# A matrix-vector product inside a matmul stream: units loaded two tiles ahead, four array quarters per visit, column sums by transposes

## The chip, the cores and the metric

The kernel runs on one core of one Trainium2 chip. The metric is the time of one execution in device microseconds (us); lower is better. Three runs of the kernel before took 2824.03, 2825.85 and 2832.98 us; their median is 2825.85 us.

## What is computed

The reference is two transformer-like blocks on 256 tokens of width 2048 (and 256 context tokens), in float32. Every layer begins with a modulation: a vector of 2048 conditioning values, passed through SiLU, is multiplied by a matrix of 2048 x 6144 and gives shift, scale and gate for the 2048 features. Cut to what matters:

```python
c_act = jax.nn.silu(c)
shift, scale, gate = jnp.split(c_act @ w_ada[l] + b_ada[l], 3, axis=-1)
h = rms_norm(x, norm_w[l]) * (1.0 + scale[:, None, :]) + shift[:, None, :]
...
x = x + gate[:, None, :] * y
```

There are four such layers. In the first two a second vector (that of the context) goes through the same matrix. A block below is 256 of the 6144 outputs; a layer has 24 blocks, and a block's weights are 2048 x 256 floats, 2 MB.

## The kernel before, in words

**Tiles of the large products.** All large matrix products are cut into 343 tiles, numbered q through the whole program: 49 for each of two input projections (phases `ac_in` and `ax_in`, tiles 0 to 97), 16 each for two output projections (`ac_out`, `ax_out`, tiles 98 to 129), and so on. A tile is 128 output features: SyncE (SP) loads its 1 MB of weights into one of four slots of `ring` (`load`, L729), ScalarE rounds it to the upper half of a two-term float32 form (`upper`, L861), VectorE subtracts to get the lower half (`lower`, L1476), and TensorE runs 16 x 3 matmuls (`part_of_tile`, L2390) in two halves of 24. SP may load tile Q once tile Q-4 is done (`tile_done`). ScalarE and VectorE prepare tile q+2 while TensorE works on q. Between the halves of a tile, and at fixed slots of a phase, other work is put into TensorE's stream: the attention heads of the first layer (lines L2463 to L2532, from tile 12 of each phase on, a head every four tiles), and the modulation.

**The first 16 blocks** of modulation are done ahead of tile 0 (L2328 to L2340), from whole 2 MB loads.

**The next 24 blocks, called gemv here, are the subject.** A block's weights come in eight units of 256 KB (two k-tiles of 128 rows x 256 columns), loaded by `load_gemv` (L713) into three buffers that lie where some constants of later phases go. TensorE's `gemv_units` (L2351) multiplies each k-tile with a stationary slice of `act_all` of 128 x 32 (three columns of it are real vectors) and accumulates in the PSUM bank `A[3]`; k-tile k goes to output partitions 32*(k%4) onward, that is, to one of four column quarters of the array, so that four partial sums of a block arise in four groups of 32 partitions. `gemv_units_by` (L101) sets the rate: eight units in 11/3 tiles, so two or three a tile, with TensorE's use from tile 8 to tile 95. Units that SP loads behind the weights of tile Q are used in the middle of tile Q-2; a unit's load waits until the unit three before it is used (`gemv_used`).

When a block is complete, ScalarE copies the bank to a row tile (`gemv_rows_out`, L908), and in the middle of the next tile TensorE adds the four groups and turns rows into columns by two matmuls against a 128 x 3 constant (`grouped_columns`, L2321, L2324), into the free half of the result bank of the tile before. VectorE adds the bias and stores (`mod_event`, L1514; `mod_store`, L1448, L1456 to L1461). The first half of the tile after waits for that store (`gemv_out`, L2399).

**The other 56 blocks** (28 pairs) are multiplied by GpSimd (POOL): `load_pool` (L720) brings units of 512 KB into two buffers, one a tile from tile 8 to tile 97, and POOL does four instructions for each (L829 twice, L834 or L836 and L837). When a pair is complete, TensorE transposes it in the middle of some tile (`MOD_COLS_AT`, L126 to L135; L2388), and waits there for POOL if it isn't done. The table keeps clear of the tiles in `GEMV_COLS_AT`.

**Other transfers there.** In tiles 2 to 9 ScalarE issues a store of the input, 512 KB a tile (L1016). An attention head's weights (L757, L758) are 0.9 MB.

**SP's order** is that of `load`: weights of tile Q, the gemv units, the POOL unit, and every fourth tile the two weights of an attention head (L757, L758). SP issues in order: what stands behind a waiting load waits too.

## Time and profile before

| | |
|---|---|
| median of three runs | 2825.85 us |
| the profiled execution's own time | 2830.09 us |
| its span, first to last instruction | 2828.3 us |
| TensorE busy | 2692.7 us, 95% of the span |
| granted TensorE clock, mean | 0.971 |
| VectorE, ScalarE, GpSimd busy | 58%, 43%, 59% |
| tiles 0 to 97 | 124.79 to about 976 us |
| gemv matmuls | 178.4 to 963.4 us |

Busy times are of the one profiled execution. Matmuls overlap: a line of the timeline shows the start and length of a row of instructions of one source line, and the next may begin before it ends; what counts is the distance of starts. A TensorE record of a float32 matmul counts twice (two passes), so a gemv k-tile is two records and a unit is four: "x8" is two units, "x12" three. The large products are in a rounded form and count once. In brackets stands the idle time before the row and what ended it.

### The profile page before, as it was taken

To read this page: it belongs to the slowest core of one execution; us is meant where nothing else is said; L and a number is where in the kernel's file an instruction comes from. 1 tells how busy PE (TensorE), PEld (TensorE's weight loads), DVE (VectorE), ACT (ScalarE), POOL (GpSimd) and SP (SyncE) were. 2 spreads that over 40 slices of the span, in tenths; PEclk is the share of its full clock that TensorE was granted. 3 is DMA by queue.
4 is the path that set the end of the run, shared out by engine and by line. 5 is a ranking of instruction groups with operands and counts; after the bars stand their busy time and mean duration, and the time that the engine had idled before them with its cause. 6 is when DMAs were issued, how large, how long until landed. Compare 5 with 4: busy or idle time off the path is not lost.

```text
span 2828.3 us, 49288 instructions
## 1 busy us (share of the span) xinstructions
PE 2692.7 (95%) x21319; PEld 2453.7 (87%) x21319; DVE 1639.2 (58%) x1891; ACT 1204.9 (43%) x1422; POOL 1657.9 (59%) x875
## 2 busy tenths in 40 slices
PE   5799999999999999999999969999999899999999
PEld 3489989878889899989999958999889889998799
DVE  2343444553444657777676655764676557656763
ACT  1233444333333434353577354633454446434452
POOL 0057777997778798998555803064578440456530
PEclk8699999999999999999999979999999999999999
DMA  9999998998887997777555836665567656655565
GB/s 337 287 308 267 264 265 252 278 293 244 241 245 229 271 272 226 222 219 206 164 160 155 233 91 179 177 167 142 178 180 212 194 164 165 172 142 164 171 183 154
DMA packets 842264, 599.09 MB, mean 212 GB/s; under 512 B 22070, under 2 KB 764864, under 8 KB 841536
## 3 DMA queue, kind: packets, MB, share of 16 engines
q1 hardware_dynamic: 838224, 582.83, 71.4%
q10 hardware_dynamic: 3824, 13.11, 1.2%
q8 instruction: 169, 2.77, 0.4%
q14 instruction: 47, 0.39, 0.0%
HBM read 589.46 MB, written 6.29 MB: 211 GB/s over the span
## 4 chain that ended last, share of the span: by engine, by line
PE 77%; POOL 7%; DVE 6%; DMA 6%; ACT 2%; SPq 1%; issue 1%; DVEq 0%; POOLq 0%; ACTq 0%
PE G L2407 52%; PE G L2426 5%; POOL ring L829 4%; DMA ring<-in_w_mod_dram 3%; PE A L2364 2%; POOL mod_rows L837 2%; DMA const<-in_w_mod_dram 2%; DVE ring_r L1481 1%; POOL ring L836 1%; PE A L2491 1%; DMA ring<-in_w_ada_dram 1%; PE A L2497 1%; PE A L2494 1%; PE A L2675 1%; PE G L2513 1%
## 5 line engine op out<-in xcount | busy, mean ns | idle before, releaser
L829 POOL TENSOR_SCALAR ring<-ring,act_in 128x512 f32<-128x512 f32 x448 | 956.3, 2145 | 1022.7 <-DMA ring<-in_w_ada_dram 793.7
L2407 PE MATMUL G<-H_r,ring_r 128*128 128x256 f32 x9008 | 1495.7, 286 | 32.2 <-DVE S_r L1470 19.5
L2407 PEld LDWEIGHTS G<-H_r,ring_r 128*128 128x128 f32 x9008 | 1307.5, 191 | 57.9 <-issue 40.2
L1481 DVE TENSOR_TENSOR ring_r<-ring,ring_r 128x2048 fp32r<-128x2048 f32 x346 | 827.3, 2393 | 279.6 <-ACT ring_r L870 278.4
L870 ACT ACTIVATE ring_r<-ring 128x2048 fp32r<-128x2048 f32 x346 | 661.8, 1913 | 372.9 <-PE G L2407 87.9
L2407 PE MATMUL G<-M_r,ring_r 128*128 128x256 f32 x4464 | 769.0, 283 | 0.0
L2407 PEld LDWEIGHTS G<-M_r,ring_r 128*128 128x128 f32 x4464 | 630.9, 189 | 9.6 <-issue 9.0
L2407 PE MATMUL G<-S_r,ring_r 128*128 128x256 f32 x1536 | 437.1, 285 | 0.0
L837 POOL TENSOR_TENSOR mod_rows<-mod_rows,ring 128x512 f32<-128x512 f32 x196 | 337.6, 1722 | 15.4
L836 POOL TENSOR_TENSOR ring<-ring 128x512 f32<-128x512 f32 x196 | 316.9, 1617 | 16.4
L2407 PEld LDWEIGHTS G<-S_r,ring_r 128*128 128x128 f32 x1536 | 295.5, 192 | 0.1
L2426 PE MATMUL G<-ring_r,H_r 128*128 128x512 f32 x512 | 177.1, 416 | 6.3 <-DVE M L2194 6.3
L883 ACT ACTIVATE S<-G 128x256 f32<-128x256 f32 (+1 forms) x106 | 40.6, 383 | 225.5 <-PE G L2407 225.3
L2426 PEld LDWEIGHTS G<-ring_r,H_r 128*128 128x128 f32 x512 | 98.2, 192 | 35.4 <-DVE M L2194 8.0
L1524 DVE TENSOR_REDUCE small<-G 128x2 f32<-128x256 f32 x46 | 19.5, 425 | 136.8 <-PE G L2388 136.8
L2364 PE MATMUL A<-const,act_in 128*32 128x256 f32 x768 | 71.7, 392 | 13.4 <-DMA const<-in_w_mod_dram 12.1
L1703 DVE SCALAR_TENSOR_TENSOR X<-G,mod,X 128x256 f32<-128x256 f32 x80 | 38.5, 481 | 74.8 <-PE G L2407 74.3
L883 ACT ACTIVATE M<-G 128x256 f32<-128x256 f32 x72 | 27.6, 384 | 125.5 <-PE G L2407 125.5
L2426 PE MATMUL G<-ring_r,S_r 128*128 128x512 f32 x192 | 77.5, 404 | 0.0
L2334 PE MATMUL G<-ring,act_in 128*32 128x256 f32 x512 | 49.3, 551 | 17.7 <-DMA ring<-in_w_mod_dram 17.7
L883 ACT ACT_TABLE_LOAD x43 | 55.2, 1283 | 20.4 <-PE G L2407 19.8
L1600 DVE TENSOR_REDUCE small<-G 128x1 f32<-128x256 f32 (+1 forms) x32 | 17.7, 555 | 66.9 <-PE G L2517 66.9
(447 smaller groups left out, 2632.8 us busy)
## 6 DMA issues: line engine op xcount, KB each, us to landing
ring<-in_w_in_dram SPq DMA_DIRECT2D x120, 1024.0 KB, 5.7
ring<-in_a_w_in_dram SPq DMA_DIRECT2D x98, 1024.0 KB, 6.8
ring<-in_w_ada_dram SPq DMA_DIRECT2D x192, 512.0 KB, 6.3
const<-in_w_mod_dram SPq DMA_DIRECT2D x192, 256.0 KB, 5.4
ring<-in_c_w_in_dram SPq DMA_DIRECT2D x48, 1024.0 KB, 5.8
ring<-in_w_mod_dram SPq DMA_DIRECT2D x16, 2048.0 KB, 18.0
ring<-in_a_w_out_dram SPq DMA_DIRECT2D x32, 1024.0 KB, 6.2
ring<-in_w_out_dram SPq DMA_DIRECT2D x32, 1024.0 KB, 5.9
```

Of the source, the lines that this page charges most:

```text
L829: g.mark(pool.tensor_scalar(w[:, i, :], w[:, i, :], act_in[:, k, c:c + 1], None, ALU.mult))
L836: g(pool.tensor_tensor(w[:, 0, :], w[:, 0, :], w[:, 1, :], ALU.add))
L837: ins = pool.tensor_tensor(total, total, w[:, 0, :], ALU.add)
L870: act.activation(w_up(tl), w_raw(tl), ACT.Copy).then_inc(w_hi, 1)
L883: act.activation(dst, G[tl.bank][0:rows, 0:SEQ], func).then_inc(bank_free[tl.bank], 1)
L1481: v.tensor_tensor(w_low(tl), w_raw(tl), w_up(tl).bitcast(F32), ALU.subtract).then_inc(w_lo, 1)
L1703: v.scalar_tensor_tensor(out=x[:, j, :], in0=G[tl.bank][:, 0:SEQ], scalar=mod[:, gate:gate + 1], in1=x[:, j, :], op0=ALU.mult, op1=ALU.add ...
L2334: ins = pe.matmul(G[2 * (b % 2)][o:o + 32, 0:BW], act_all[:, 3 * k:3 * k + 32], wide(b % 4)[:, k, :], start=(k < 4), stop=(k >= KT - 4))
L2364: ins = pe.matmul(A[3][o:o + 32, 0:BW], act_all[:, 3 * k:3 * k + 32], gemv_unit(m)[:, i, :], start=(k < 4), stop=(k >= KT - 4), skip_group ...
L2407: ins = pe.matmul(G[tl.bank][:, 0:SEQ], w, x, start=(k == 0 and n_ == 0), stop=(k == KT - 1 and n_ == 2))
L2426: ins = pe.matmul(G[first.bank][:, :], x, w, start=(k == 0 and n_ == 0), stop=(k == KT - 1 and n_ == 2))
L2491: ins = pe.matmul(A[0][:, SEQ:2 * SEQ], wq[:, k, 0:P], QL[:, k, :], start=(k == 0), stop=(k == RT - 1))
```

## The change

Gemv goes by pairs of units, one pair in the middle of each of the tiles 2 to 97: four matmuls, one for each array quarter (`gemv_pair`). There are four unit buffers. Pair p is loaded behind the weights of tile p+3 and used at tile p+2; its load waits until pair p-2 is used. The column sums are made by two exact transposes of the row tile, and VectorE adds the four groups with a `tensor_reduce` ahead of the bias. The row tile and a fourth unit buffer take new memory; `pcol` moves behind `act_in` in one tensor, so that TensorE waits for `pcol` (`par_c`) before its first matmul. The folding of the norm's gains (`fold_norm`), with its wait for all 24 blocks, moves from ahead of `ac_out` to `ax_out`, tile 1. `MOD_COLS_AT` is computed as before, around the new `GEMV_COLS_AT`.

```diff
-def gemv_units_by(q):
-
-    begin = [10 + 11 * n // 3 for n in range(GEMV_BLOCKS + 1)]
-    return sum(min(8, max(0, -(-8 * (q + 1 - a) // (b - a)))) for a, b in zip(begin, begin[1:]))
+GEMV_FIRST = 2
+
+
+def gemv_pair_at(q):
+
+    p = q - GEMV_FIRST
+    return p if 0 <= p < GEMV_UNITS // 2 else None
...
+POOL_TILE = unit_tiles(pool_units_by, POOL_UNITS)
+GEMV_COLS_AT = {GEMV_FIRST + 4 * _n + 4: _n for _n in range(GEMV_BLOCKS)}
...
-        act_all = sb("act_in", [P, 3 * KT + 32])
+        act_all = sb("act_in", [P, 3 * KT + ROW_TILES * P])
+        pcol = act_all[:, 3 * KT:3 * KT + ROW_TILES * P]
...
-        gemv_at = [late[0][0], late[0][0] + 2 * BW, late[1][0]]
-        gemv_rows_at = con("keep")
+        gemv_at = [late[0][0], late[0][0] + 2 * BW, late[0][0] + 4 * BW, late[1][0]]
+        gemv_rows_at = sb("gemv_rows_at", [P, BW])
...
             def load_gemv(m):
                 l, j = MOD_BLOCKS[m // 8]
                 k = 2 * (m % 8)
-                if m >= 3:
-                    sp.wait_ge(gemv_used, m - 2)
-                sp.dma_start(gemv_unit(m), mod_w[l][:, k:k + 2, j * BW:(j + 1) * BW]).then_inc(gemv_full[m % 3], 16)
+                if m >= 4:
+                    sp.wait_ge(gemv_used, m // 2 - 1)
+                sp.dma_start(gemv_unit(m), mod_w[l][:, k:k + 2, j * BW:(j + 1) * BW]).then_inc(gemv_full[m % 4], 16)
...
-                for m in range(gemv_units_by(tl.q - 1), gemv_units_by(tl.q)):
-                    load_gemv(m)
+                pair = gemv_pair_at(tl.q - 1)
+                if pair is not None:
+                    load_gemv(2 * pair)
+                    load_gemv(2 * pair + 1)
...
-                    mod_store(*MOD_BLOCKS[n], three(G[(q - 1) % 2], BW), 2, gemv_out)
+                    groups = G[(q - 1) % 2][:, BW:2 * BW].rearrange("p (t g r) -> p t r g", t=2, g=4)[:, :, 0:2, :]
+                    got = cols[:, 40:44].rearrange("p (t i) -> p t i", i=2)
+                    V(v.tensor_reduce(got, groups, AX.X, ALU.add))
+                    mod_store(*MOD_BLOCKS[n], got, 2, gemv_out)
...
+            pe.wait_ge(par_c, 1)
...
-            def gemv_units(units):
-
-                for m in units:
-                    n, u = divmod(m, 8)
-                    pe.wait_ge(gemv_full[m % 3], 16 * (m // 3 + 1))
...
-                    for i in range(2):
-                        k = 2 * u + i
-                        o = 32 * (k % 4)
-                        ins = pe.matmul(A[3][o:o + 32, 0:BW], act_all[:, 3 * k:3 * k + 32], gemv_unit(m)[:, i, :],
-                                        start=(k < 4), stop=(k >= KT - 4), skip_group_check=True)
-                    ins.then_inc(gemv_used, 1)
+            def gemv_pair(p):
+
+                n, u = divmod(p, 4)
+                for m in (2 * p, 2 * p + 1):
+                    pe.wait_ge(gemv_full[m % 4], 16 * (m // 4 + 1))
...
+                for g in range(4):
+                    k = 4 * u + g
+                    ins = pe.matmul(A[3][32 * g:32 * g + 32, 0:BW], act_all[:, 3 * k:3 * k + 32],
+                                    gemv_unit(2 * p + g // 2)[:, g % 2, :], start=(u == 0), stop=(u == 3),
+                                    skip_group_check=True)
+                ins.then_inc(gemv_used, 1)
...
-                    grouped_columns(G[tl.bank], BW, gemv_rows_at, gemv_cols)
-                gemv_units(GEMV_AT.get(q, ()))
+                    for t in range(2):
+                        ins = pe.transpose(G[tl.bank][:, BW + t * P:BW + (t + 1) * P], gemv_rows_at[:, t * P:(t + 1) * P], ident)
+                    ins.then_inc(gemv_cols, 1)
+                pair = gemv_pair_at(q)
+                if pair is not None:
+                    gemv_pair(pair)
```

**SP's queue from the end of the first 16 blocks on.** `a_w_in` rows are tile weights, `const` rows with 2x256 gemv units, `ring` rows with 2x512 POOL units, `E` rows an attention head. Before:

```order
L739 DMA ring<-in_a_w_in_dram 128x16x128 x9
L727 DMA ring<-in_w_mod_dram 128x2x512
L739 DMA ring<-in_a_w_in_dram 128x16x128
L727 DMA ring<-in_w_mod_dram 128x2x512
L739 DMA ring<-in_a_w_in_dram 128x16x128
L718 DMA const<-in_w_mod_dram 128x2x256 x3
L727 DMA ring<-in_w_mod_dram 128x2x512
L757 DMA E<-in_a_w_qb_dram 128x4x192
```

and now:

```order
L736 DMA ring<-in_a_w_in_dram 128x16x128 x4
L715 DMA const<-in_w_mod_dram 128x2x256 x2
L736 DMA ring<-in_a_w_in_dram 128x16x128
L715 DMA const<-in_w_mod_dram 128x2x256 x2
L736 DMA ring<-in_a_w_in_dram 128x16x128
L715 DMA const<-in_w_mod_dram 128x2x256 x2
L736 DMA ring<-in_a_w_in_dram 128x16x128
L715 DMA const<-in_w_mod_dram 128x2x256 x2
L736 DMA ring<-in_a_w_in_dram 128x16x128
L715 DMA const<-in_w_mod_dram 128x2x256 x2
```

The gemv loads begin behind tile 3 in place of tile 10, two a tile, and the POOL units (from tile 8 on) stand behind them.

**TensorE around tile 12 of `ax_in`** (`S`,`X` and `E` rows are attention heads, `mod_rows` the transposes of POOL's blocks). Before, tiles 63 and 64 hold three units each, and POOL's pair comes in 64 and 65:

```order
L2324 MATMUL G<-const 128x3 x2
L2364 MATMUL A<-const,act_in 32x256 x6
L2525 MATMUL A<-const,X 128x128 x4
L2407 MATMUL G<-M_r,ring_r 128x256 x24
L2532 MATMUL A<-X 128x128 x4
L2525 MATMUL A<-const,X 128x128 x4
L2407 MATMUL G<-M_r,ring_r 128x256 x24
L2364 MATMUL A<-const,act_in 32x256 x6
L2388 MATMUL G<-const,mod_rows 128x128 x2
```

and now, from tile 62 on:

```order
L2382 MATMUL G<-const,gemv_rows_at 128x128 x2
L2370 MATMUL A<-const,act_in 32x256 x4
L2525 MATMUL G<-X 128x256 x2
L2529 MATMUL G<-S,X 128x256 x2
L2525 MATMUL G<-X 128x256 x2
L2529 MATMUL G<-S,X 128x256 x2
L2419 MATMUL G<-M_r,ring_r 128x256 x48
L2370 MATMUL A<-const,act_in 32x256 x4
L2400 MATMUL G<-const,mod_rows 128x128 x2
```

Each tile holds four gemv matmuls, the columns are two 128-wide transposes, and POOL's pair is taken one tile earlier (63 in place of 64). The same shift falls on the pairs at tiles 15 (was 16) and 55 (was 56).

## Rows read from the trace of the kernel before

**Rows 1.** TensorE's waits over the span: us in total, times, longest.

```profile
PE A L2364 <- DMA const<-in_w_mod_dram: 12.1, 13, 2.7
```

**Rows 2.** Timeline of TensorE, tiles 8 to 11.

```profile
178.39 2.20 PE L2364 MATMUL A<-const,act_in 128*32 128x256 f32 x12 [1.43 <-DMA const<-in_w_mod_dram]
180.52 7.37 PE L2407 MATMUL G<-H_r,ring_r 128*128 128x256 f32 x48
189.36 1.38 PE L2364 MATMUL A<-const,act_in 128*32 128x256 f32 x8 [1.48 <-DMA const<-in_w_mod_dram]
190.90 0.63 PE L2364 MATMUL A<-const,act_in 128*32 128x256 f32 x4 [0.16 <-DMA const<-in_w_mod_dram]
191.46 5.95 PE L2407 MATMUL G<-H_r,ring_r 128*128 128x256 f32 x48
197.57 1.38 PE L2364 MATMUL A<-const,act_in 128*32 128x256 f32 x8 [0.17 <-DMA const<-in_w_mod_dram]
```

**Rows 3.** Timeline of TensorE, tiles 48 to 58 and 63.

```profile
529.61 1.38 PE L2364 MATMUL A<-const,act_in 128*32 128x256 f32 x8 [0.53 <-DMA const<-in_w_mod_dram]
...
544.08 1.32 PE L2364 MATMUL A<-const,act_in 128*32 128x256 f32 x8 [0.59 <-DMA const<-in_w_mod_dram]
...
558.34 2.03 PE L2364 MATMUL A<-const,act_in 128*32 128x256 f32 x12 [0.28 <-DMA const<-in_w_mod_dram]
...
568.30 2.50 PE L2364 MATMUL A<-const,act_in 128*32 128x256 f32 x12 [2.07 <-DMA const<-in_w_mod_dram]
570.72 6.88 PE L2407 MATMUL G<-M_r,ring_r 128*128 128x256 f32 x48
...
586.22 0.50 PE L2324 MATMUL G<-const 128*128 128x3 f32 x4
586.65 0.64 PE L2364 MATMUL A<-const,act_in 128*32 128x256 f32 x8
587.22 0.64 PE L2468 MATMUL A<-S,const 64*64 64x256 f32 x2
...
594.53 1.39 PE L2364 MATMUL A<-const,act_in 128*32 128x256 f32 x8 [0.80 <-DMA const<-in_w_mod_dram]
595.85 0.44 PE L2388 MATMUL G<-const,mod_rows 128*128 128x128 f32 x2
596.05 4.15 PE L2407 MATMUL G<-M_r,ring_r 128*128 128x256 f32 x33
...
611.33 1.32 PE L2364 MATMUL A<-const,act_in 128*32 128x256 f32 x8 [2.75 <-DMA const<-in_w_mod_dram]
...
656.57 1.06 PE L2364 MATMUL A<-const,act_in 128*32 128x256 f32 x12
```

**Rows 4.** Timeline of TensorE, tiles 94 and 95.

```profile
954.88 1.35 PE L2364 MATMUL A<-const,act_in 128*32 128x256 f32 x8 [1.39 <-DMA const<-in_w_mod_dram]
...
962.41 0.63 PE L2364 MATMUL A<-const,act_in 128*32 128x256 f32 x4 [0.30 <-DMA const<-in_w_mod_dram]
963.19 0.63 PE L2364 MATMUL A<-const,act_in 128*32 128x256 f32 x4 [0.15 <-DMA const<-in_w_mod_dram]
```

**Rows 5.** Windows: length, busy of PE, PEld, DVE, ACT, POOL; granted clock; DMA share; GB/s.

```profile
125.00:140.00 15.00, 15.00 (x112) 15.00 (x113) 7.63 (x5) 5.28 (x5) 0.00 (x0) 0.86 0.46 119
140.00:155.00 15.00, 15.00 (x129) 15.00 (x129) 5.84 (x3) 5.72 (x5) 0.00 (x0) 1.00 0.95 282
...
170.00:185.00 15.00, 13.33 (x96) 11.67 (x96) 5.01 (x2) 4.21 (x3) 14.54 (x9) 0.89 1.11 348
```

**Rows 6.** SP's waits from 560 to 620 us: us in total, times, longest.

```profile
SPq L727 <- POOL mod_rows L837: 12.6, 4, 5.3
```

**Rows 7.** Timeline of POOL: the last instruction of its unit 47.

```profile
580.81 1.29 POOL L837 TENSOR_TENSOR mod_rows<-mod_rows,ring 128x512 f32<-128x512 f32 x1
```

**Rows 8.** The page: a reduce of VectorE out of PSUM.

```profile
L1524 DVE TENSOR_REDUCE small<-G 128x2 f32<-128x256 f32 x46 | 19.5, 425 | 136.8 <-PE G L2388 136.8
```

More of the change, by code:

```diff
@@ L528, in build @@
                                                           sem("first_used"))
-        gemv_full = [sem(f"gemv_full{i}") for i in range(3)]
+        gemv_full = [sem(f"gemv_full{i}") for i in range(4)]
         pool_full = [sem(f"pool_full{i}") for i in range(2)]
@@ L815, in _ @@
             g = Signals(pool, g_own)
-            for what, value in ((one_col[:, :], 1.0), (mean_col[:, :], 1.0 / D), (act_all[:, :], 0.0)):
+            for what, value in ((one_col[:, :], 1.0), (mean_col[:, :], 1.0 / D)):
                 g.mark(pool.memset(what, value))
@@ L846, in _ @@
             act.wait_ge(crow_t, 1)
-            act.wait_ge(g_own, 3)
+            act.wait_ge(g_own, 2)
             for i in range(3):
@@ L1718, in pairs, with fold_norm @@
                 return mod[:, at:at + 2 * KT].rearrange("p (k i) -> p k i", i=2)
[L1720 to L1725 removed]
+            def fold_norm():
+                v.wait_ge(gemv_out, GEMV_BLOCKS)
+                V.mark(v.tensor_tensor(pairs(0), pairs(MOD_AT[1] + 2 * KT), both("ln_g"), ALU.mult))
+                V(v.tensor_tensor(pairs(2 * KT), pairs(MOD_AT[1] + 2 * KT), both("ln_b"), ALU.mult))
+                V(v.tensor_tensor(pairs(2 * KT), pairs(2 * KT), pairs(MOD_AT[1]), ALU.add))
+                for name in ("ln_g", "ln_b"):
+                    at = ROWS[name][0]
+                    V(v.tensor_scalar(pcol[:, at:at + KT], pcol[:, at:at + KT], ALPHA, None, ALU.mult))
             for phase, x, s, chain in (("ac_out", XH, 1, Pace(turn_y())), ("ax_out", X256, 0, Pace(norm(0, XH, H_hi)))):
@@ L1734, in _ @@
                     mod_event(FIRST[phase][0] + j)
+                    if phase == "ax_out" and j == 1:
+                        fold_norm()
                     chain.upto(2 * j + 1)
```

42 lines of the change are left out of this document (14 added, 28 removed).

## The prediction

> **What bounds the kernel now.** I read the busy table first: TensorE is busy for 95% of the span, so what counts is the little time in which it waits or runs slowly. The list of its waits has one line that belongs to the code changed: 13 waits of the gemv matmuls for their own loads, 12.1 us in all [rows 1]. The timeline shows where they are and that they cost more than their idle time. They stand in three places: tiles 8 to 10, tiles 48 to 58, and tiles 94 and 95 [rows 2 to 4]; between these, while attention heads stretch a tile, there are none. Undisturbed, two units (x8) take 0.64 us and three (x12) 1.06 us (at 586.65 and 656.57 us) [rows 3]; after a wait the same x8 takes 1.3 to 1.4 us. And behind some waits the next tile's 48 matmuls take 7.37 or 6.88 us where 5.95 is usual [rows 2, 3]; around the first of these the granted clock was 0.89 of the 2.4 GHz level [rows 5], so that part of it ran at 1.2 GHz.
>
> So a wait is priced as its idle time, plus the group's length over 0.64 (or 1.06), plus the slow tile behind it. First place: 1.43 + 1.14, then 1.48 + 0.16 + 0.95, then 0.17 + 0.74, and 1.42 for the slow tile: 7.5 us [rows 2]. Second: 1.27, 1.27, 1.25, 3.51, 1.55, 3.43 for the six waits, and 0.93 for the slow tile: 13.2 us [rows 3]. Third: 2.10 and 1.07: 3.2 us [rows 4]. Together **23.9 us**: what can go if no gemv matmul ever waits.
>
> **Loads two tiles ahead.** A pair now stands behind the weights of tile p+3, waits for the middle of tile p, and is used in the middle of tile p+2. Before, a unit went out behind tile Q for use at Q-2, and with three buffers the second unit of a tile had to wait for the middle of the tile before. So a gemv load gets about one tile (6.5 us: 5.95 and 0.57 [rows 2, 3]) more. Whether it helps depends on what made the load late, and that differs by place.
>
> *Tiles 8 to 10.* The DMA engines were full (share 1.11, 348 GB/s), but in tiles 0 to 2 they had half idle (share 0.46) [rows 5]. The change starts at tile 2, and through tile 13 it asks for 24 units instead of 14: ten more of 256 KB, 2.6 MB, or 7.5 us at 348 GB/s. It has about 8 us of idle share (0.54 of 15 us) to put them in, but four buffers let in only the first pairs, and tiles 2 to 9 also store a copy of the input, with share 0.95 already [rows 5]. So the extra tile of lead (6.5 us) is about eaten by the extra bytes. Ends: all 7.5 us go, or 7.5 us more are waited for; I take half, **-3.5 us**.
>
> *Tiles 48 to 58.* Here there are no heads, a tile is short, and SP waits for POOL: 12.6 us in 60 us [rows 6]. Tile weights stand behind POOL's units in SP's queue, so POOL sets the pace, and more lead lets TensorE run ahead only until something else of POOL's is needed. That comes at tile 55, where TensorE now takes POOL's pair in the middle, one tile earlier than before. POOL was done with it at 582.1 us [rows 7], and TensorE was in the middle of tile 55 at 586.65 [rows 3]: 4.5 us of room. So of the 8.2 us lost up to there (1.27 + 1.27 + 1.25 + 3.51 + 0.93) at most 4.5 can go, and of the 5.0 us behind it all: 9.5 at best, 0 at worst. I take two thirds, **-6.5 us**, as the weights too are late here.
>
> *Tiles 94 and 95.* 3.2 us at best; but the last pairs now fall on tiles 96 and 97, 1 MB more where the loads were late. Half: **-1.5 us**.
>
> **The matmuls themselves.** That four quarters work at once is not new. The eight records of an x8 last 0.64 us, 80 ns each, and consecutive k-tiles went to different quarters before too. Both kernels issue 384 of these matmuls. What changes is the grouping: a third unit costs 1.06 - 0.64 = 0.42 us, half a pair 0.32, and 14 tiles had three units: **-1.4 us**, from 0 to -2.
>
> The Trainium skill (TensorEngine Tiling (Array Packing), Overview: Key Properties) says that tiles of the array can load weights and multiply in parallel, and that a change of tiling mode drains the engine. A visit has one change in and one out before and after. Were the units before one after the other, two visits merged into one would save more; that is a rival below.
>
> **Columns.** Two matmuls of 3 columns (four records, next start after 0.43 us) become two transposes (two records; next start after 0.20 us in the case of POOL's; at 586.22 and 595.85 us [rows 3]). 24 times at most 0.23: 0 to -5.5 us; a gemv group follows in place of a tile, so I take less than half, **-2.4 us**.
>
> **VectorE.** 24 times one reduce of some 0.43 us [rows 8] and one more semaphore pass. It lies beside TensorE: the columns come in the middle of a tile, and the store is waited for only at the start of the next, 2.9 us later (half of 5.95). Cost 0; if VectorE came to it later than that, up to 0.6 us each, 14 us. The fold of the gains, the wait for `pcol` (TensorE's first loads are later), the changed constants: 0.
>
> **Sum:** -3.5 - 6.5 - 1.5 - 1.4 - 2.4 = -15.3 us. The profiled execution took 2830.09 us and would take 2814.8. It lies 4.2 us above the median of the runs, 2825.85; the same difference from the median gives 2810.5, and I say **2810 us**. A measurement of this kernel tells 0.3% from no change, 8.5 us.
>
> **Rivals.**
>
> *A. The waits move and stay.* What made gemv late is not lead but supply: the DMA queue in tiles 8 to 10, POOL in tiles 48 to 58. TensorE then waits as long for tile weights or for POOL's pair. Only grouping and columns are left: -3.8 us, **2822 us**, no change to a measurement. For it: share 1.11 [rows 5], SP's waits for POOL [rows 6]. Against it: the waits that exist are for gemv alone, none of that stretch for tile weights.
>
> The Trainium skill (DMA: Bandwidth & Descriptors, Issuing engines are not separate DMA queues) says that all DMAs run on the same 16 engines and interleave; issuing sooner adds no bandwidth, which is this case. The share of 1.11 agrees.
>
> *B. All of it goes.* No wait, and the full gain of grouping and columns: -23.9 - 2 - 5.5, **2794 us**. Against it: tile 55.
>
> *C. Slower: tile weights late in tiles 4 to 12.* With gemv from tile 2 a tile asks for 1 MB of weights, 0.5 MB of gemv, 0.5 MB of stored input, from tile 5 on 0.5 MB for POOL: 2.6 MB, 7.5 us at 348 GB/s where TensorE needs 6.5; at the 282 GB/s at share 0.95 [rows 5], 8.8 us at full share. Tile 7's head adds 0.9 MB. Tiles 5 to 9 then fall behind by 8 to 14 us. It decides the case if the weights land later than the two roundings before their first matmul allow: then all of it is waited for, and each of some six tiles after a wait loses 1.4 us of clock as the tile at 180.52 did [rows 2]: 16 to 22 us in place of the 7.5 there now. With no gain in the other places and the 3.8 of grouping and columns: +5 to +11 us; **2836 us** near its upper end. Against it: weights have three tiles of lead.
>
> *D. The packing is new after all.* If before only pairs of quarters overlapped and now four do, a unit would cost half of its 0.32 us: 192 times 0.14 is -27 us on top, **2783 us**. Against it: the 80 ns a record, and x8 and x12 in proportion. By the skill's page named above, up to four would run at once in either kernel.
>
> **Chances.** The forecast 0.58, A 0.28, B 0.05, C 0.06, D 0.03. Faster by over 0.3%: the forecast, B and D, 0.66; within: A, 0.28; slower: C, 0.06. The range runs from 2796, just short of B, to no change, 2826: it holds the forecast with most of its ends, and A.
>
> **What would show it.** In the profile after, the waits of gemv matmuls for their loads should be under 3 us, and the x8 groups all 0.64 us. Right for tiles 48 to 58: TensorE waits for POOL's transposes at tile 55, under 5 us. A is right if waits of tile matmuls for VectorE's rounding, or of transposes for POOL, take over what gemv lost. C shows as idle time before tile matmuls between 140 and 200 us and a lower granted clock there. D shows as x8 groups well under 0.6 us. The forecast is wrong if the first 976 us shrink by less than 8 us or if the stretch behind grows by what they give.

## The result and the profile after

In the same comparison the kernel before took 2830.23 us and the changed one 2821.34 us (medians of 16 runs each): ratio 0.997, 95% interval 0.9961 to 0.9978, some 9 us less. The forecast was 15.3 us less. A second comparison of the same two kernels, further down, gave 0.9957 (0.9944 to 0.9971), 12 us less. So the direction held, the size did not. The profiled execution took 2825.29 us (span 2823.5), 4 us above the median of its kernel.

TensorE's waits in the stretch of the gemv tiles (us in total, times, longest), for the kernel after:

```profile
PE G L2419 <- DVE ring_r L1480: 8.1, 3, 5.3
PE A L2485 <- DVE S L1577: 4.4, 2, 3.8
PE G L2419 <- DVE mod L1455: 3.7, 1, 3.7
PE G L2400 <- POOL mod_rows L836: 1.9, 1, 1.9
PE G L2382 <- ACT S L882: 1.8, 1, 1.8
PE A L2475 <- DVE S L1555: 1.4, 1, 1.4
PE A L2370 <- DMA const<-in_w_mod_dram: 0.6, 1, 0.6
```

The last line answers to [rows 1]: the gemv matmuls (now L2370) waited 12.1 us for their loads, and now 0.6. What stands above it is new, but for 5.3 us of the first line (ahead of tile 0, in both kernels). Each new line is a wait for something that stands *behind* a load, behind VectorE or behind POOL: rounded weights (`ring_r`), sums of squares (L2475, L2485), ScalarE's copies (L2382), POOL's pair (L2400), a store (L1455). Idle time of TensorE went from the gemv units to the work next to them.

To see where the time went, I take the start of each tile's first matmul in the timelines of both profiles and subtract. The first column is tile 0's start against the kernel before; each other column is what the tiles gained (-) or lost (+) against it in that stretch. The last column is the whole span.

```
us against the profile of before; columns 2 on: change in a stretch of tiles
                       0    0-2   2-12  12-47  47-61  61-94  94-98  98-107  rest   span
after               -0.3   -0.4   +1.7   -3.7   +1.3   -4.2   -2.1   +1.8   +1.2   -4.8
after, 2nd profile  +0.5   +0.3   +2.0   -3.7   -1.2   -4.2   -2.1   +1.5   -2.2   -9.1
```

The two profiles of the changed kernel agree to 0.3 us in most columns; tiles 47 to 61 and the rest differ by 2.5 and 3.4 us. In column 2-12 the changed kernel has issued ten units more by its end, five x8 of 0.57 us to the next start, 2.85 us, so there the place itself gained about 1 us.

**Tiles 8 to 10**, timeline of TensorE after; it answers to [rows 2]:

```profile
195.67 0.41 PE L2382 MATMUL G<-const,gemv_rows_at 128*128 128x128 f32 x2 [1.82 <-ACT S L882]
196.01 1.08 PE L2370 MATMUL A<-const,act_in 128*32 128x256 f32 x8
197.70 3.58 PE L2485 MATMUL A<-one_col,S 128*128 128x1 f32 x16 [0.60 <-DVE S L1577]
201.14 8.22 PE L2419 MATMUL G<-H_r,ring_r 128*128 128x256 f32 x48
```

The gemv group no longer waits; the transposes ahead of it wait 1.82 us for ScalarE, and the tile behind still takes 8.22 us.

**Tiles 52 to 60**, the same view; it answers to [rows 3]:

```profile
558.72 3.11 PE L2419 MATMUL G<-M_r,ring_r 128*128 128x256 f32 x24 [2.50 <-DVE ring_r L1480]
...
570.46 1.99 PE L2475 MATMUL A<-S,one_col 128*128 128x256 f32 x8 [1.39 <-DVE S L1555]
...
580.57 0.44 PE L2400 MATMUL G<-const,mod_rows 128*128 128x128 f32 x2 [1.87 <-POOL mod_rows L836]
...
609.27 0.64 PE L2370 MATMUL A<-const,act_in 128*32 128x256 f32 x8 [0.58 <-DMA const<-in_w_mod_dram]
613.72 3.57 PE L2485 MATMUL A<-one_col,S 128*128 128x1 f32 x16 [3.81 <-DVE S L1577]
617.16 8.41 PE L2419 MATMUL G<-M_r,ring_r 128*128 128x256 f32 x48
```

The wait of 3.81 us can be followed back. SP's queue, then ScalarE, then VectorE, in the kernel after:

```profile
596.59 0.37 SPq L724 DMA_DIRECT2D ring<-in_w_ada_dram  x1
597.00 0.47 SPq L756 DMA_DIRECT2D E<-in_a_w_qb_dram  x1
597.51 1.44 SPq L757 DMA_DIRECT2D E<-in_a_w_kvb_dram  x1
599.00 0.51 SPq L736 DMA_DIRECT2D ring<-in_a_w_in_dram  x1
```

```profile
607.68 1.91 ACT L869 ACTIVATE ring_r<-ring 128x2048 fp32r<-128x2048 f32 x1 [8.07 <-DMA ring<-in_a_w_in_dram]
```

```profile
609.62 2.29 DVE L1480 TENSOR_TENSOR ring_r<-ring,ring_r 128x2048 fp32r<-128x2048 f32 x1 [5.87 <-ACT ring_r L869]
611.83 1.83 DVE L1577 TENSOR_TENSOR S<-E 128x256 f32<-128x256 f32 x4
```

SP may issue POOL's unit (L724) only when POOL has done the one two before, and a tile's weights (L736) stand behind it. They go out at 599.00, behind POOL's unit and a head's weights, and ScalarE waits 8.07 us for them. VectorE's rounding then waits 5.87 us for ScalarE, its squares (L1577) stand behind that rounding, and TensorE waits for the squares until 613.72.

**Tiles 98 and 99.** TensorE, then VectorE, then POOL, after:

```profile
973.91 0.38 PE L2382 MATMUL G<-const,gemv_rows_at 128*128 128x128 f32 x2
974.04 3.08 PE L2419 MATMUL G<-H_r,ring_r 128*128 128x256 f32 x24
980.78 4.49 PE L2419 MATMUL G<-H_r,ring_r 128*128 128x256 f32 x23 [3.66 <-DVE mod L1455]
```

```profile
976.56 2.93 DVE L1480 TENSOR_TENSOR ring_r<-ring,ring_r 128x2048 fp32r<-128x2048 f32 x1 [1.19 <-ACT ring_r L869]
979.42 0.16 DVE L1520 TENSOR_REDUCE cols<-G 128x4 f32<-128x16 f32 x1
979.61 1.03 DVE L1455 SCALAR_TENSOR_TENSOR mod<-cols,act_in 128x4 f32<-128x4 f32 x1
```

```profile
977.42 3.19 POOL L836 TENSOR_TENSOR mod_rows<-mod_rows,ring 128x512 f32<-128x512 f32 x1
```

The last block's transposes are done at 974.3. VectorE rounds the weights of tile 100 first, because in `ac_out` `lower` stands ahead of `mod_event`, and stores the block at 980.64. Tile 99 waits for that store.

### The profile page after: what moved, and what is told of

It reads as the page before. It is cut to its first block, busy times and chain, and to the rows that moved or that the text cites. A ratio compares the mean times of both kernels' runs of the same rounds, so it can differ in the third digit from the quotient of the medians.

```text
span 2823.5 us, 49284 instructions
## 1 busy us (share of the span) xinstructions
PE 2684.4 (95%) x21271; PEld 2448.9 (87%) x21271; DVE 1655.6 (59%) x1915; ACT 1205.1 (43%) x1422; POOL 1642.1 (58%) x874
## 4 chain that ended last, share of the span: by engine, by line
PE 75%; POOL 8%; DVE 7%; DMA 5%; ACT 2%; issue 1%; SPq 1%; POOLq 0%; DVEq 0%; ACTq 0%
PE G L2419 52%; POOL ring L828 5%; PE G L2438 4%; DMA ring<-in_w_mod_dram 3%; POOL mod_rows L836 2%; POOL ring L835 2%; PE A L2370 2%; DVE ring_r L1480 2%; PE A L2503 1%; PE A L2509 1%; PE A L2506 1%; PE G L2525 1%; PE A L2687 1%; PE A L2544 1%; PE G L2668 1%
## 5 line engine op out<-in xcount | busy, mean ns | idle before, releaser
L828 POOL TENSOR_SCALAR ring<-ring,act_in 128x512 f32<-128x512 f32 x448 | 948.1, 2127 | 1032.0 <-DMA ring<-in_w_ada_dram 801.5
L1480 DVE TENSOR_TENSOR ring_r<-ring,ring_r 128x2048 fp32r<-128x2048 f32 x346 | 834.3, 2413 | 295.8 <-ACT ring_r L869 294.9
L836 POOL TENSOR_TENSOR mod_rows<-mod_rows,ring 128x512 f32<-128x512 f32 x196 | 325.4, 1660 | 15.4
L835 POOL TENSOR_TENSOR ring<-ring 128x512 f32<-128x512 f32 x196 | 323.4, 1650 | 16.3
L1705 DVE SCALAR_TENSOR_TENSOR X<-G,mod,X 128x256 f32<-128x256 f32 x80 | 38.5, 481 | 74.2 <-PE G L2419 73.9
L2370 PE MATMUL A<-const,act_in 128*32 128x256 f32 x768 | 61.9, 394 | 0.6 <-DMA const<-in_w_mod_dram 0.6
```

Of the source, the lines that this page charges most:

```text
L828: g.mark(pool.tensor_scalar(w[:, i, :], w[:, i, :], act_in[:, k, c:c + 1], None, ALU.mult))
L835: g(pool.tensor_tensor(w[:, 0, :], w[:, 0, :], w[:, 1, :], ALU.add))
L836: ins = pool.tensor_tensor(total, total, w[:, 0, :], ALU.add)
L1480: v.tensor_tensor(w_low(tl), w_raw(tl), w_up(tl).bitcast(F32), ALU.subtract).then_inc(w_lo, 1)
L1705: v.scalar_tensor_tensor(out=x[:, j, :], in0=G[tl.bank][:, 0:SEQ], scalar=mod[:, gate:gate + 1], in1=x[:, j, :], op0=ALU.mult, op1=ALU.add ...
L2370: ins = pe.matmul(A[3][32 * g:32 * g + 32, 0:BW], act_all[:, 3 * k:3 * k + 32], gemv_unit(2 * p + g // 2)[:, g % 2, :], start=(u == 0), st ...
```

## The experiments

Theory 1 says that POOL sets the pace of tiles 47 to 61, so that the gain of the lead is given back there. Theory 2 says that the late store at tile 98 takes the rest. The rivals are the bytes (the DMA engines are full), the lead itself, and one profile's luck. Each ratio is to runs of the kernel before in the same comparison.

| kernel | median, us | ratio to before | 95% interval |
|---|---|---|---|
| after, again | 2818.37 | 0.9957 | 0.9944 to 0.9971 |
| store first | 2821.96 | 0.9964 | 0.9953 to 0.9976 |
| gemv from tile 0 | 2818.00 | 0.9957 | 0.9942 to 0.9972 |
| POOL at even pace | 2806.71 | 0.9912 | 0.9896 to 0.9927 |
| before, POOL at even pace | 2822.57 | 0.9965 | 0.9954 to 0.9977 |
| even pace, gemv from tile 0 | 2802.34 | 0.9899 | 0.9885 to 0.9912 |
| after, POOL's work halved | 2807.55 | 0.9914 | 0.9898 to 0.9931 |
| before, POOL's work halved | 2819.72 | 0.9961 | 0.9946 to 0.9975 |
| one tile less of lead | 2831.57 | 0.9998 | 0.9987 to 1.0009 |
| even pace, one tile less of lead | 2826.24 | 0.9980 | 0.9967 to 0.9993 |
| even pace, columns as before | 2805.43 | 0.9908 | 0.9894 to 0.9921 |
| even pace with a gap in tiles 8 to 12, gemv from tile 0 | 2806.57 | 0.9911 | 0.9896 to 0.9926 |
| even pace, store first | 2807.86 | 0.9915 | 0.9900 to 0.9931 |
| the last version | 2799.31 | 0.9887 | 0.9872 to 0.9901 |

And by stretches of tiles, as above (us against the profile of before):

```
                       0    0-2   2-12  12-47  47-61  61-94  94-98  98-107  rest   span
store first         +0.3   +0.7   +0.8   -3.7   +1.5   -4.2   -2.1   +0.1   +1.6   -5.1
gemv from tile 0    +1.1   +1.7   +1.4   -4.5   -1.0   -3.5   -2.8   -2.5   -2.0  -12.2
even pace           +0.3   +0.1   +0.2   -3.5  -15.9   -3.9   -2.1   +2.7   -1.0  -23.0
before, even pace   +0.9   +0.4   -0.2   +3.5  -12.0   +0.2   -0.2   -2.4   +2.2   -7.5
even, from tile 0   +1.2   +1.7   +1.2   -4.0  -15.7   -3.5   -2.9   -2.7   -3.3  -28.0
after, halved       -0.1   +0.6   +0.7   -3.7  -13.7   -4.2   -1.7   +1.2   +1.7  -19.4
before, halved      +0.9   +0.3   +0.3   +0.0  -12.1   -0.0   +1.2   -2.1   +3.6   -7.9
one tile less       -0.2   -0.4   +5.2   -3.1   +4.6   -4.2   +4.6   -2.4   -1.7   +2.2
even, one less      +1.3   +0.4   +4.4   +9.1  -13.0   -3.9   +2.5   -1.7   -3.8   -4.7
even, old columns   -0.1   -0.4   +1.6   -2.4  -15.6   -2.9   -1.9   -1.4   -1.9  -25.0
even+gap, tile 0    +0.4   +1.8   -4.9   +3.0  -15.5   -3.7   -2.3   -2.5   +0.6  -23.1
even, store first   +0.4   -0.1   +1.8   -3.2  -15.9   -3.9   -2.1   -1.7   -4.5  -29.3
last version        +0.7   +2.1   -5.1   -4.4  -14.4   -3.2   -2.6   -2.5   -2.1  -31.5
```

**The changed kernel again** (no edit).

> The changed kernel, unchanged: a second profile, to see what of the first one repeats. Every theory expects the ratio 0.997 again (2821 us against 2830). Theory 1 (POOL sets the pace of tiles 47 to 60, so the lead is given back there as waits for VectorE's rounding and for POOL): the waits of tile matmuls for ring_r and of the transposes for POOL come again, 6 to 10 us together between tiles 47 and 61, and that stretch gains less than 3 us on the kernel before. Theory 2 (the last block's store at tile 98 is late): the wait of tile 99's first matmul for VectorE's mod store comes again, 3 to 4 us. Rival: one profile's luck; the waits then lie elsewhere or add up to less than half.

Measured: 0.9957. The wait before tile 99 came again (3.4 us). In tiles 47 to 61 the waits came again but not the same ones: 5.0 us of L2475 for VectorE's squares at 574.92, 2.1 us of the transposes for ScalarE, 1.0 us of L2485; the stretch gained 1.2 us where it had lost 1.3. So the place repeats, and which instruction pays does not.

**The store first.**

```diff
                     chain.upto(2 * j)
+                    if phase == "ac_out" and j == 0:
+                        mod_event(FIRST[phase][0] + j)
                     lower(FIRST[phase][0] + j + LEAD)
-                    mod_event(FIRST[phase][0] + j)
+                    if phase != "ac_out" or j:
+                        mod_event(FIRST[phase][0] + j)
```

> In ac_out tile 98 VectorE reduces and stores the last gemv block before it rounds tile 100's weights, instead of after. Theory 2: the wait before tile 99 (3.66 us) falls below 0.5 us and tiles 98 to 100 take some 5 us less; the lead is then kept to tile 107, where now 1.8 us come back because a wait for POOL that the kernel before had is gone, so the whole gains 2 to 5 us on the changed kernel, ratio to the kernel before 0.9955 to 0.996. Rival: tile 100's weights, now rounded later, take the wait over (tile 100's first matmul waits for ring_r 2 to 3 us), ratio 0.997 as without the edit.

Measured: 0.9964, not told apart from the change. The wait was gone, but TensorE then waited 1.4 us for VectorE's `added` (L1705) and 1.7 us for POOL's pair (L2403) before tile 107, and tiles 98 to 107 took 1.7 us less than after, not 5. The edit does what it says, and most of it is hidden.

**Gemv from tile 0.**

```diff
-GEMV_FIRST = 2
+GEMV_FIRST = 0
```

> All pairs two tiles earlier (tile 0 to 95 in place of 2 to 97), nothing else. Theory 2: the last store then comes at tile 96, in the ordinary order of VectorE, and the 3.66 us before tile 99 and the slow tile 98 are gone: 3 to 5 us. On tiles 8 to 10 the theories differ. Supply theory (the extra bytes of the early start fill the DMA queue): the first pairs fall in tiles 0 to 2, where the DMA engines were half idle, so the waits and slow groups of tiles 8 to 10 shrink by 1 to 3 us. Lead theory (it was lead alone): no change there, since each pair has the same lead. Rival, slower: tiles 0 to 3 lose 2 us or more each because tile weights stand behind gemv in the queue that early. Ratio by theory 2 with supply 0.9945 to 0.996; by the rival 0.997 to 0.999.

Measured: 0.9957. The store at tile 96 is in time: tiles 98 to 107 take 4.3 us less than after (-2.5 against +1.8). Tiles 0 to 2 lose 2.1 us more than after; two pairs stand there now (1.1 us). Tiles 2 to 12 took 0.3 us less, not the 1 to 3 of the supply theory: starting earlier frees nothing there. What does, a later run shows. The whole did not gain on the change either, which had 0.9957 too in this comparison; the 4.3 us are seen in the profile alone.

**POOL at even pace.** Five units fewer in the tiles without heads, five more where heads run.

```diff
+POOL_EXTRA, POOL_SKIP = (20, 28, 36, 70, 78), (47, 50, 53, 56, 59)
...
-    first = max(0, min(q, 97) - 7)
+    first = max(0, min(q, 97) - 7) + sum(e <= q for e in POOL_EXTRA) - sum(e <= q for e in POOL_SKIP)
```

> POOL's units are given out otherwise: none behind tiles 47, 50, 53, 56 and 59, where no heads run and POOL is never idle, and a second one behind tiles 20, 28, 36, 70 and 78, where heads run and POOL is idle a quarter of the time. Theory 1: tiles 47 to 61 lose their waits for VectorE's rounding and for POOL (8 to 10 us of idle time with the slow tiles behind them); the stretch shortens by 6 to 11 us, and the kernel by as much less 1 to 3 us in the heads' tiles, ratio 0.994 to 0.996. Rival (bytes, not POOL, set the pace there): no change in that stretch beyond 2 us, ratio 0.997, and waits in tiles 20 to 40 could make it 0.998.

Measured: 0.9912, better than theory 1 said. Tiles 47 to 61 gained 15.9 us. Windows from 520 to 620 us (length; busy time of PE, PEld, DVE, ACT, POOL; granted clock, DMA share, GB/s), the kernel after:

```profile
520.00:620.00 100.00, 89.58 (x725) 81.52 (x725) 56.36 (x56) 37.36 (x37) 95.83 (x51) 0.95 0.99 278
```

and with POOL at even pace:

```profile
520.00:620.00 100.00, 100.00 (x854) 90.94 (x854) 60.25 (x56) 42.91 (x43) 85.24 (x41) 1.00 1.01 293
```

Twelve of POOL's units took 93.5 us there, 7.8 us each, by its timeline after (the first and the last unit's first rows):

```profile
524.44 3.10 POOL L828 TENSOR_SCALAR ring<-ring,act_in 128x512 f32<-128x512 f32 x2
...
617.93 3.13 POOL L828 TENSOR_SCALAR ring<-ring,act_in 128x512 f32<-128x512 f32 x2
```

TensorE needs 6.5 us a tile (5.95 and 0.57), so POOL cannot give one unit a tile at that pace. Left alone it could: the unit from 574.72 to 580.61, with no rounding of weights by VectorE (L1480) beside it, took 5.9 us, the one from 556.62 to 566.60, with two roundings, 10.0. All of POOL's instructions of more than 2 us in this window lie beside such a rounding; that the rounding holds them up is read from this overlap, and no run took it away. With even pace POOL went from 95.83 us busy in 100 to 85.24, and TensorE from 89.58 to all of the 100 us, at a granted clock of 1.00 of the 2.4 GHz level. SP's waits say why; after, then with even pace, in the same 100 us:

```profile
SPq L724 <- POOL mod_rows L836: 28.9, 9, 5.7
SPq L715 <- PE A L2370: 12.8, 6, 4.6
SPq L724 <- POOL mod_rows L833: 5.4, 2, 2.9
```

```profile
SPq L718 <- PE A L2373: 43.3, 15, 3.3
SPq L739 <- PE G L2422: 18.9, 12, 3.3
SPq L727 <- POOL mod_rows L839: 3.7, 3, 2.8
```

SP stood 34.3 us for POOL, and with even pace 3.7; now it waits for TensorE, as it should when TensorE is the bound. ScalarE's waits for weights in the same window, after and with even pace:

```profile
ACT ring_r L869 <- DMA ring<-in_a_w_in_dram: 51.3, 12, 8.1
```

```profile
ACT ring_r L872 <- DMA ring<-in_a_w_in_dram: 9.1, 10, 2.2
```

**Is it POOL's time or its bytes?** Even pace also takes five loads of 512 KB out of the stretch. So POOL's work was halved with all its loads kept, in the kernel after and before. Up to the 88th unit, one of a unit's two products and, but for a pair's first unit, one of its two additions are left out, so those columns of the modulation lack terms.

```diff
-                    for i in range(2):
+                    for i in range(1 if n < 11 else 2):
...
-                        g(pool.tensor_tensor(w[:, 0, :], w[:, 0, :], w[:, 1, :], ALU.add))
+                        if n >= 11:
+                            g(pool.tensor_tensor(w[:, 0, :], w[:, 0, :], w[:, 1, :], ALU.add))
```

> The changed kernel; POOL leaves out one of a unit's two products and one of its two additions up to the 88th unit (so those columns of the modulation are left out of the result), while all its loads stay. POOL's time for a unit falls from 7.9 to about 4 us, the bytes stay. Theory 1 (POOL's time sets the pace of tiles 47 to 61): the waits for ring_r and for POOL in that stretch go, it gains 13 to 20 us on the changed kernel's own, ratio to the kernel before 0.990 to 0.9925. Rival (bytes: it was 5 units fewer to load there that helped when POOL's pace was evened out): the stretch gains less than 4 us, ratio 0.996 to 0.997.

> The kernel before with POOL's work left out in the same way. Theory P: gemv waits of tiles 48 to 58 below 3 us, that stretch gains 10 to 16 us; what the change gives then, against this kernel, is grouping, columns and tiles 94 to 95 less the late store: 4 to 9 us, so ratio 0.993 to 0.995 to the kernel before. Theory L: gemv waits over 6 us stay, and the change gives 12 us or more with POOL out of the way: ratio 0.996 to 0.998. Bytes: 0.999 to 1.0.

> The kernel before, with POOL's units given out as in the run with even pace (none behind tiles 47, 50, 53, 56, 59; a second one behind 20, 28, 36, 70, 78), and nothing of the change. If pace alone was the matter (theory P: a gemv load was late only because SP stood behind POOL): the gemv waits of tiles 48 to 58 fall below 3 us, the stretch from tile 47 to 61 gains 10 to 16 us, and the ratio to the kernel before is 0.994 to 0.9955. If lead and pace are both needed (theory L: with one tile of lead and a second unit that waits for the middle of the tile before, gemv stays late here): the gemv waits stay over 6 us, the stretch gains less than 6 us, ratio 0.997 to 0.9985. If it was bytes: nothing changes, 0.999 to 1.0.

Measured: after 0.9914, before 0.9961, before with even pace 0.9965. Tiles 47 to 61 gained 13.7, 12.1 and 12.0 us. The window of the kernel after with halved work:

```profile
520.00:620.00 100.00, 99.75 (x850) 90.80 (x847) 57.03 (x60) 42.52 (x42) 56.27 (x29) 0.98 1.09 313
```

The DMA engines moved 313 GB/s there, more than the 278 of the kernel after, and TensorE did not wait: bytes were not the bound, POOL's time was. It was also the cause before: with one tile of lead, as in the kernel before, the gemv waits of that stretch fell from 7.0 to 0.2 us with even pace and to 1.2 us with halved work. The whole gained less than theory P said, in both runs of the kernel before: 0.9965 where it had 0.994 to 0.9955, and 0.9961 where it had 0.993 to 0.995. With even pace tiles 12 to 47 lost 3.5 us. The loss lies at tiles 20, 28 and 36 (3.2 us of it), those with a second POOL unit, and most of it is the gemv group there, late behind that unit. TensorE in tile 20, the kernel before and then with even pace:

```profile
286.53 1.06 PE L2364 MATMUL A<-const,act_in 128*32 128x256 f32 x12
```

```profile
287.60 1.94 PE L2367 MATMUL A<-const,act_in 128*32 128x256 f32 x12
```

The changed kernel with even pace has the same second units and did not lose there (-3.5 against -3.7 us): that is the lead at work, and with a tile less of it, further down, those tiles lose again.

What the change is worth then follows from pairs: 2806.71 against 2822.57 us with even pace, 15.9 us less by medians of two comparisons, 15.0 by the ratios; 2807.55 against 2819.72 with halved work, 12.2 us less; 9 to 12 us less with POOL as it is. With POOL out of the way theory P had 4 to 9 us for it and theory L 12 or more, and L is right here.

**One tile less of lead**, with POOL as it is and at even pace.

```diff
-                if m >= 4:
-                    sp.wait_ge(gemv_used, m // 2 - 1)
+                if m >= 2:
+                    sp.wait_ge(gemv_used, m // 2)
...
-                pair = gemv_pair_at(tl.q - 1)
+                pair = gemv_pair_at(tl.q - 2)
```

> The change with one tile less of lead: a pair stands behind the weights of tile p+4 (not p+3) and waits for the middle of tile p+1 (not p); pairs, columns and buffers as in the change. Theory L (the lead carries the gain): the gemv waits come back, 8 to 12 us in all, and the ratio to the kernel before is 0.9985 to 1.0. Theory P (POOL's pace sets tiles 47 to 61 with any lead; lead counts only where the DMA engines are full, tiles 8 to 12 and 94 to 97): gemv waits of 3 to 8 us come back, mostly there, in tiles 47 to 61 they take the place of the waits for rounding and for POOL, and the whole loses 0 to 4 us against the change, ratio 0.9955 to 0.998.

> The same step back in lead, with POOL at even pace. Theory P: with POOL out of the way one tile of lead is enough in tiles 47 to 61 (the kernel before waited 0.2 us there for gemv, once POOL was evened out): gemv waits there stay below 1 us, those of tiles 8 to 12 and 94 to 97 come back with 2 to 5 us, ratio 0.992 to 0.993 against 0.9912 with two tiles. Theory L: the waits come back in all three places, over 8 us, ratio 0.9945 or more.

Measured: 0.9998 and 0.998. Without the second tile of lead nothing is left of the gain. TensorE's gemv waits from tile 0 to tile 100 in the first of the two:

```profile
PE A L2370 <- DMA const<-in_w_mod_dram: 23.8, 14, 4.9
```

Theory P missed here twice. It had said that lead counts only where the DMA engines are full. With even pace it held for tiles 47 to 61 (one wait of 1.4 us, -13.0 against -15.9), but waits of 7.4 us came back in tiles 12 to 47, which lost 9.1 us and had gained 3.5 with two tiles of lead. So POOL's pace and the lead are both needed. Pairs with one tile of lead wait longer than the kernel before did with its units (23.8 against 12.1 us [rows 1]); that a pair waits for both of its loads before its first matmul, and that its loads now wait for the whole pair ahead where a unit waited for the one three before, may be why, but neither was tried alone.

**The columns as before**, with POOL at even pace.

```diff
-                    for t in range(2):
-                        ins = pe.transpose(G[tl.bank][:, BW + t * P:BW + (t + 1) * P], gemv_rows_at[:, t * P:(t + 1) * P], ident)
-                    ins.then_inc(gemv_cols, 1)
+                    grouped_columns(G[tl.bank], BW, gemv_rows_at, gemv_cols)
...
-                    V(v.tensor_reduce(got, groups, AX.X, ALU.add))
-                    mod_store(*MOD_BLOCKS[n], got, 2, gemv_out)
+                    mod_store(*MOD_BLOCKS[n], three(G[(q - 1) % 2], BW), 2, gemv_out)
```

> The change with POOL at even pace, but the gemv columns by two matmuls of 3 columns as before, and no reduce on VectorE. My sum had 2.4 us for the transposes (24 times 0.1); the traces after have the next work start 0.31 us behind the transposes where it was 0.43 behind the matmuls, 24 times 0.12 = 2.9 us. So 2 to 3 us more in the 24 visits, and 0.4 us less of VectorE's store before tile 99: the ratio goes from 0.9912 to 0.992. Rival (the columns lie beside other work): no difference between the tiles' starts, 0.9912.

Measured: 0.9908, no different. Both halves of the expectation show in the stretches, and the second is far larger than I said: tiles 12 to 94 took 2.4 us more (-20.9 against -23.3), and tiles 98 to 107 took 4.1 us less. There the store, VectorE's rows:

```profile
961.08 2.71 DVE L1483 TENSOR_TENSOR ring_r<-ring,ring_r 128x2048 fp32r<-128x2048 f32 x1 [1.42 <-ACT ring_r L872]
963.71 0.15 DVE L1458 SCALAR_TENSOR_TENSOR mod<-G,act_in 128x4 f32<-128x4 f32 x1
```

takes 0.15 us, and tile 99 waits 0.57 us:

```profile
964.00 8.16 PE L2417 MATMUL G<-H_r,ring_r 128*128 128x256 f32 x67 [0.57 <-DVE mod L1458]
```

67 matmuls in 8.16 us are at full speed (48 in 5.9), while after its wait of 3.66 us the changed kernel ran tile 99 in 7.3 us (980.78 to 988.06).

**The late store without POOL behind it**, the edit of "store first" on top of even pace.

> The change with POOL at even pace (0.9912), gemv from tile 2 as in the change, and in tile 98 VectorE stores the last gemv block before it rounds tile 100's weights. With POOL as in the change that edit took the wait before tile 99 away, but TensorE then waited for POOL's pair and for VectorE behind it. Theory S (the late store costs its full price once POOL is out of the way): tiles 98 to 100 take 4 to 6.5 us less than with even pace alone, and 2.5 to 5 us of it are left at tile 107; ratio 0.9895 to 0.9905. Rival (something else stands behind it in tiles 100 to 107): the gain at tile 107 is under 1.5 us, ratio 0.991 to 0.9915.

Measured in the profile: tiles 98 to 107 took 4.4 us less than with even pace alone (-1.7 against +2.7), as theory S said. The time did not confirm it: 0.9915, interval 0.9900 to 0.9931, where 0.9895 to 0.9905 was expected; its runs lie between 2800.8 and 2813.9 us, and the profile is of the fastest of them. The 4 us are shown in the profile, not in the median.

**Even pace and gemv from tile 0**, the two edits above together.

> The change with POOL at even pace, and gemv from tile 0 to 95. In the kernel with POOL at even pace tile 99 waited 3.6 us for the last block's store, and tile 98 was slow; with gemv from tile 0 that wait did not come. With POOL no longer late behind it nothing should take this place: tiles 98 to 101 take 5 to 6 us less, against 3 us more in tiles 0 to 8 as that run showed; 2 to 5 us less than with pace alone, ratio 0.990 (0.9895 to 0.991). Rival (absorbed again, by POOL's pairs or the residual at tiles 100 to 107): 0.9915, as with pace alone, or a little more.

Measured: 0.9899, as expected. Tiles 98 to 107 took 5.4 us less than with even pace alone, tiles 0 to 12 2.6 us more.

**A gap for POOL in tiles 8 to 12**, gemv from tile 0.

```diff
-POOL_EXTRA, POOL_SKIP = (20, 28, 36, 70, 78), (47, 50, 53, 56, 59)
+POOL_EXTRA, POOL_SKIP = (16, 20, 24, 28, 32, 36, 64, 70, 76, 82), (8, 9, 10, 11, 12, 47, 50, 53, 56, 59)
```

> POOL at even pace and gemv from tile 0, and POOL's units also left out behind tiles 8 to 12, with ten second units in the heads' tiles in place of five. Supply theory for tiles 8 to 12 (the DMA engines are full there, 1.06 of their share, so weights are late whatever the lead): 0.5 MB less a tile frees 1.5 us a tile; the waits there (3.4 us for VectorE's sums, and the slow tile behind) go, tiles 8 to 12 shrink by 4 to 8 us against the run with gemv from tile 0 and five units moved, ratio 0.9875 to 0.989. Rival (weights alone fill the engines there, or POOL late in the heads' tiles takes it back): 0.9895 to 0.991.

Measured: 0.9911. Tiles 2 to 12 took 6.1 us less than without the gap, as the supply theory said, and tiles 12 to 47 7.0 us more: with six second units in tiles 16 to 36 SP stood 32.9 us for POOL between 320 and 420 us, and the transposes waited 5.0 us for ScalarE.

**The last version**, gemv from tile 0, leaves POOL's units out behind tiles 9 to 11 only, and has three second units ahead of tile 47 in place of six.

```diff
+POOL_EXTRA, POOL_SKIP = (20, 28, 36, 64, 70, 76, 82, 88), (9, 10, 11, 47, 50, 53, 56, 59)
```

> Gemv from tile 0, POOL's units left out behind tiles 9, 10, 11 and 47, 50, 53, 56, 59, with second units behind 20, 28, 36 (as in the run with even pace) and 64, 70, 76, 82, 88. Supply theory for tiles 8 to 12: these shrink by 4 to 6 us against the run with five units moved and gemv from tile 0, as they did with units left out behind tiles 8 to 12; and with only three second units in tiles 20 to 36 in place of six, the 6 us that came back between tiles 28 and 40 stay gone. Then the ratio is 0.988 (0.987 to 0.989), 3 to 6 us better than 0.9899. Rival (the units put behind tiles 64 to 88 make POOL late there, or tiles 48 to 60 wait again): 0.9895 to 0.991.

Measured: 0.9887 (0.9872 to 0.9901), 2799.31 against 2830.58 us: 31 us less than before, within the expectation. Windows from 185 to 215 us, with gemv from tile 0 and five units moved:

```profile
185.00:200.00 15.00, 13.32 (x120) 11.80 (x112) 5.39 (x5) 5.89 (x5) 10.26 (x7) 1.00 1.08 331
200.00:215.00 15.00, 13.28 (x88) 12.74 (x89) 8.89 (x14) 7.25 (x7) 14.50 (x8) 0.77 1.08 324
```

and in the last version:

```profile
185.00:200.00 15.00, 14.81 (x134) 13.35 (x126) 6.02 (x8) 6.44 (x6) 0.00 (x0) 1.00 1.11 343
200.00:215.00 15.00, 15.00 (x137) 13.66 (x137) 9.41 (x13) 7.08 (x8) 12.81 (x7) 1.00 1.04 290
```

With POOL idle the DMA engines are still full in the first window (1.11), but a unit for POOL is issued only at 195.33 us; ahead of it stand tile weights, gemv, a head's weights and the stored input. It is POOL's bytes that count here, not its time: with its work halved and all loads kept, tiles 2 to 12 of the changed kernel took only 1.0 us less (+0.7 against +1.7), where leaving units out brought 6. TensorE was busy for 29.8 us of 30 in place of 26.6, and the granted clock stayed at 1.00 where it had fallen to 0.77.

## Why the prediction was off

**The waits of gemv** went as said: 0.6 us (under 3 forecast), and the x8 groups last 0.64 us but for the one at 196.01. The lead does it: with a tile less, they are back.

**Tiles 48 to 58, the term that failed.** The prediction took -6.5 us; the two profiles gave +1.3 and -1.2. It had the mechanism on the page (weights stand behind POOL's units in SP's queue [rows 6]) and used it for one thing only, POOL's pair at tile 55, which did wait (1.87 us, "under 5"): the sign that it had named came, and the term failed all the same. For all that SP issues behind POOL's unit is late by the same amount: weights, so ScalarE's rounding, so VectorE's rounding and squares. POOL's 7.8 us a unit against TensorE's 6.5 us a tile is a rate, and lead is a stock that such a rate eats up. Rival A described this ("waits of tile matmuls for VectorE's rounding, or of transposes for POOL, take over"), with 2822 us. That this figure lies beside the 2821.34 measured is luck: A took 3.8 us off 2825.85, and 9 to 12 us were measured, from a kernel before at 2830.23. Its sign against itself, that no tile weights were waited for before, was no sign: gemv stood in the same queue and paid first.

**Tiles 8 to 10** gave about 1 us, not 3.5. Supply was the bound, as the pricing of that place said; the half was too much. That issuing sooner frees nothing, as A said of this place, is what gemv from tile 0 showed (0.3 us). POOL's units out of the way are worth 6 us there, which none of the terms had.

**Tiles 94 and 95**: 2.1 us between tiles 94 and 98 in both profiles, 1.5 forecast.

**Columns**: 2.4 us forecast for 24 visits, 2.4 us measured over the 20 of tiles 12 to 94. **Grouping**: the stretches without waits, tiles 12 to 47 and 61 to 94, gained 7.9 us. The gemv rows, counted to the next start, took 43.8 us there before and 38.8 after. Of these 5.0 us, 3.4 are units done earlier or later (12 fewer, of 0.285 us each), which is no gain of the whole, and 1.6 the grouping: twelve tiles with a third unit, 0.99 us to the next start where a unit more at 0.285 makes 0.855. The columns, 18 visits of 0.43 us before and 17 of 0.31 after, make 2.5. Sixteen tiles had three units, not the 14 of the prediction, so its term should have been 1.6 us in place of 1.4, and 2.2 by this price. (Rival D's price was off as well: half of 0.32 is 0.16 us a unit, 31 us and not 27.)

**VectorE at 0** missed at one place. A reduce costs 0.16 us, less than the 0.43 of [rows 8], and 23 of the 24 stores are in time. But the prediction read only the ordinary order of VectorE. The last block's columns fall in the first tile of `ac_out`, where `lower` comes ahead of `mod_event`. With POOL as it is, the store first brought 1.7 us by tile 107 in the profile, since POOL's pair stood behind it; with POOL at even pace 4.4 us. No median shows either.

**Rivals C and D.** D did not happen: the x8 kept its 0.64 us. C's 5 to 11 us more did not come, and the tile matmuls waited for nothing between tile 0 and tile 8. But C's signs came in small behind that: ScalarE waited 6.65 us for weights until 191.65, the transposes of 195.67 waited for ScalarE, and the granted clock was 0.87 from 185 to 200 us, where it had been 1.00 (and 1.00 from 170 to 185, where it had been 0.89).

The forecast's own test (wrong if the first 976 us shrink by less than 8 us, or the stretch behind grows by what they give) does not settle it: they shrank by 7.8 us in the first profile and 8.5 in the second, and the stretch behind gave 3.0 us back in the first and shrank by another 0.6 in the second. The stretch of tiles 47 to 61 does: 6.5 us were forecast for its waits, and neither profile gained more than 1.2.

What stays open: how much of POOL's 7.8 us a unit is VectorE's rounding beside it, and the few us by which the stretch behind tile 107 differs from one profile to the next (-4.5 to +3.6).

## What to carry to other kernels

More lead cures a late load only if the queue in front of it has time to spare over the stretch: compare the rate of each engine that the issuing queue waits for, as it is beside the other engines' work and not alone, with the rate of the bound engine, stretch by stretch, before pricing buffers. Where one helper engine is slower than the bound engine in some tiles and faster in others, its share of the work should follow; moving five of its 224 units was worth 12 us on top of the change, as much as the change itself. And a moved operation has to be followed to its last occurrence, where the order around it may be another.
